# The first panel of the Up projections, one token tile at a time

**Profiler page.** The page is one execution under the profiler, slowest core; times in us unless marked ns, Lnnn a source line. Parts: engine busy times, 40 slices in busy tenths (PEclk is TensorE's granted clock), DMA queues, the critical chain, the costliest instruction groups (busy, mean ns, idle before and its releaser), DMA issues.

```text
span 2109.1 us, 34250 instructions
## 1 busy us (share of the span) xinstructions
PE 2056.8 (98%) x14836; PEld 1803.4 (86%) x14836; DVE 1439.3 (68%) x1674; ACT 1056.7 (50%) x1256; POOL 86.0 (4%) x97
## 2 busy tenths in 40 slices
PE   7899999999999999999999999999999999999998
PEld 6888888988888898997778889888889977788887
DVE  7976766567765764876667766567569576667764
ACT  4545654665653553555544455345435564444542
POOL 1000000000000000240000000000003100000000
PEclk9799999999999999999999999999999999999999
DMA  7245655435555665563402466555646533135663
GB/s 185 42 161 169 193 190 171 159 120 180 180 190 186 202 200 179 169 232 120 140 23 100 160 201 207 192 179 189 205 165 204 197 121 119 43 120 166 193 210 130
DMA packets 259789, 342.45 MB, mean 162 GB/s; under 512 B 23383, under 2 KB 169469, under 8 KB 259639
## 3 DMA queue, kind: packets, MB, share of 16 engines
q1 hardware_dynamic: 254272, 329.95, 48.3%
q0 software_dynamic: 2768, 9.08, 1.3%
q10 hardware_dynamic: 2599, 1.23, 0.5%
HBM read 338.14 MB, written 2.10 MB: 161 GB/s over the span
## 4 chain that ended last, share of the span: by engine, by line
PE 90%; DVE 7%; ACT 1%; issue 1%; DMA 0%; POOL 0%; ACTq 0%; DVEq 0%
PE trp L2152 16%; PE acc L2152 13%; PE acc L1982 12%; PE acc L1984 12%; PE acc L1983 12%; PE acc L1998 4%; PE trp L1982 2%; PE trp L1983 2%; PE trp L1984 2%; PE acc L2005 2%; PE acc L2047 1%; PE acc L2212 1%; PE acc L2590 1%; PE trp L2595 1%; PE acc L2595 1%
## 5 line engine op out<-in xcount | busy, mean ns | idle before, releaser
L1236 DVE TENSOR_TENSOR w_lo<-raw,w_hi 128x2048 fp32r<-128x2048 f32 (+1 forms) x312 | 705.2, 2262 | 372.5 <-ACT w_hi L739 370.6
L739 ACT ACTIVATE w_hi<-raw 128x2048 fp32r<-128x2048 f32 (+1 forms) x312 | 586.1, 1879 | 489.3 <-PE acc L1984 188.8
L2152 PE MATMUL trp<-xT,w_hi 128*128 128x512 f32 x960 | 228.3, 390 | 0.0
L2152 PEld LDWEIGHTS trp<-xT,w_hi 128*128 128x128 f32 x960 | 178.0, 188 | 35.4
L1982 PE MATMUL acc<-w_hi,hT_hi 128*128 128x512 f32 x528 | 205.6, 389 | 0.0
L1983 PE MATMUL acc<-w_lo,hT_hi 128*128 128x512 f32 x528 | 205.6, 389 | 0.0
L1984 PE MATMUL acc<-w_hi,hT_lo 128*128 128x512 f32 x528 | 205.5, 389 | 0.0
L1982 PE MATMUL acc<-xT,w_hi 128*128 128x256 f32 x704 | 199.7, 284 | 0.0
L1984 PE MATMUL acc<-xT,w_lo 128*128 128x256 f32 x704 | 199.4, 283 | 0.0
L1983 PE MATMUL acc<-xT,w_hi 128*128 128x256 f32 x704 | 199.4, 283 | 0.0
L2152 PE MATMUL acc<-xT,w_hi 128*128 128x512 f32 x768 | 182.6, 390 | 0.0
(11 more groups left out here) (436 smaller groups left out, 3370.5 us busy)
## 6 DMA issues: line engine op xcount, KB each, us to landing
raw<-in_ffn_w SPq DMA_DIRECT2D x184, 512.0 KB
raw<-in_w_in SPq DMA_DIRECT2D x60, 1024.0 KB
raw<-in_ffn_w_up SPq DMA_DIRECT2D x88, 512.0 KB
raw<-in_ffn_w SPq DMA_DIRECT2D x40, 1024.0 KB
raw<-in_ffn_w_down SPq DMA_DIRECT2D x20, 1024.0 KB
raw<-in_ssm_w_glu SPq DMA_DIRECT2D x16, 512.0 KB
raw<-in_kv_w SPq DMA_DIRECT2D x8, 1024.0 KB
raw<-in_w_branch_a SPq DMA_DIRECT2D x8, 1024.0 KB
```

Source lines behind the costliest of these rows:

```text
L739: A(w_hi[:, p % SPL, 0:kt, :], raw[:, p % RAW, 0:kt, :], ACT.Copy).then_inc(hi_ready, 1)
L1236: V_.tensor_tensor(w_lo[:, p % SPL, 0:kt, :], raw[:, p % RAW, 0:kt, :], w_hi[:, p % SPL, 0:kt, :].bitcast(F32), ALU.subtract).then_inc(lo_ ...
L2152: ins = mm(places(out[n // 2][:, n % 2]), weights[:, p % SPL, k, n * P:n * P + P], tokens_of(k0 + k), start=first and k == 0, stop=last an ...
```

**Timings so far.**

- time, median of 3: 2111.71 us
- profiled execution: 2110.89 us
- its span: 2109.1 us
- mean granted TensorE clock: 0.994
- TensorE (PE) busy: 2056.8 us (98%)
- VectorE (DVE) busy: 1439.3 us (68%)
- ScalarE (ACT) busy: 1056.7 us (50%)
- share of the chain that ended last: PE, DVE, ACT: 90%, 7%, 1%

**Reference program.**

```python
def conv_ffn(h, w_up, conv_w, conv_b, w_down):      # first block
    gu = h @ w_up
    g, u = gu[..., :D_FF], gu[..., D_FF:]
    ...                                             # causal conv of 3 on g
    return (jax.nn.silu(g) * u) @ w_down

def swiglu(x, w13, w2):                             # second block
    gate, up = jnp.split(x @ w13, 2, axis=-1)
    return (jax.nn.silu(gate) * up) @ w2

x = x + stick_breaking_attention(h, attn_w_q[j], k_shared, v_shared, attn_w_o[j])
x = x + conv_ffn(rms_norm(x, norm_ffn[layer]), ...)
...
x = layernorm(DN_ALPHA * x + y, ln_g[i, 1], ln_b[i, 1])
x = layernorm(DN_ALPHA * x + 0.5 * swiglu(x, ffn_w13[i, 1], ffn_w2[i, 1]), ln_g[i, 2], ln_b[i, 2])
```

**Change tried.** Ahead of the six Up projections the filling products are gone, and `turn_norm` only waits. A new `first_group` does the first group: it turns the first token tile, multiplies it with the leading part and the remainder of the first panel's weights (128 columns moving), turns the second tile and does the same for it, and then does the first panel's products with `xT_lo` and the second panel as before with 256 columns. ScalarE scales each turned 128 x 128 tile by itself, first tile first, and splits one panel of weights (`split_hi`) after this instead of ahead of it, or, for ffn0, likewise in the other order.

```diff
+            def tsplit(...):                        # ScalarE
+                if name in by_tile:
+                    for t in range(TT):
+                        for g in groups:
+                            if t == 0:
+                                act.wait_ge(sem("first_tile_turned"), 4 * by_tile[name] + g + 1)
+                            else:
+                                act.wait_ge(sem("turned"), 4 * tsplits[name] + g + 1)
+                            tr = trp[(4 * tsplits[name] + g) % TRP][:, :].rearrange("p (k t) -> p k t", k=2)
+                            for ins in scaled((2 * g, 2 * g + 1), slice(t * P, t * P + P), tr):
+                                ins.then_inc(sem("xhi_ready") if t else sem("first_tile_ready"), 1)
+                    return
...
-                gemm(f"down{f}", lambda j, u: None)
+                gemm(f"down{f}", lambda j, u: None, hold=f in (1, 3))
...
-            gemm("o", lambda j, u: None)
+            gemm("o", lambda j, u: None, hold=True)
             tsplit("ffn1", *gain_of("ffn1"))
+            split_hi(gemms["o"][-1][-1] + SPL)
...
                     dve.wait_ge(sem("xhi_ready"), 2 * n + 2)
+                    if name in by_tile:
+                        dve.wait_ge(sem("first_tile_ready"), 8 * by_tile[name] + 2 * g + 2)
...
                         pe.wait_ge(sem("xlo_ready"), 8 * tsplits[name])
+                    if name in by_tile:
+                        return
                     stay_warm(trp[3], 2)
...
+            def turn_tile(name, t):
+                for g in range(4):
+                    if g % 2 == 0:
+                        pe.wait_ge(sem("xn_ready"), XN * norms[name] + (t + 1 if g == 0 or t == 0 else XN))
+                    if t:
+                        pe.wait_ge(sem("first_tile_ready"), 8 * by_tile[name] + 2 * g + 2)
+                    bank = trp[(4 * tsplits[name] + g) % TRP]
+                    for k in range(2):
+                        ins = nc.tensor.transpose(bank[:, (2 * k + t) * P:(2 * k + t + 1) * P], xn[:, t, (2 * g + k) * P:(2 * g + k + 1) * P], ident)
+                    ins.then_inc(sem("turned") if t else sem("first_tile_turned"), 1)
+
+            def first_group(name, xname):
+                u = place(name, 0)
+                out = A4(u)
+                p, q = gemms[name][0]
+                at, half = 8 * tsplits[xname], 8 * by_tile[xname]
+                claim(u)
+
+                def leading(ready, base, p, tok):
+                    for k in range(PK):
+                        kk = panels[p][2] + k
+                        pe.wait_ge(sem(ready), base + kk + 1)
+                        for w in (w_hi, w_lo):
+                            for n in range(4):
+                                mm(out[:, n, tok], w[:, p % SPL, k, n * P:n * P + P], xT_hi[:, kk, tok],
+                                   start=kk == 0 and tok.start == 0 and w is w_hi and n % 2 == 0, stop=False, skip_group_check=True)
+
+                def rest(p):
+                    for k in range(PK):
+                        kk = panels[p][2] + k
+                        pe.wait_ge(sem("xlo_ready"), at + kk + 1)
+                        for n in range(4):
+                            ins = mm(out[:, n], w_hi[:, p % SPL, k, n * P:n * P + P], xT_lo[:, kk, :], start=False, stop=kk == KT - 1, skip_group_check=True)
+                    ins.then_inc(panel_used, 1)
+
+                turn_tile(xname, 0)
+                pe.wait_ge(lo_ready, p + 1)
+                leading("first_tile_ready", half, p, slice(0, P))
+                turn_tile(xname, 1)
+                leading("xhi_ready", at, p, slice(P, SEQ))
+                rest(p)
+                pe.wait_ge(lo_ready, q + 1)
+                leading("xhi_ready", at, q, slice(0, SEQ))
+                rest(q)
...
                 for j in range(11):
-                    if j in MERGED:
+                    if j == 0:
+                        first_group(f"up{f}", xname)
+                    elif j in MERGED:
                         merged(f"up{f}", j)
```

More of the change, by code:

```diff
@@ L483, in build @@
             ["glu", "down0", "o", "down1"] + [n for i in range(DEPTH) for n in (f"down{2 + 2 * i}", f"wo{i}", f"down{3 + 2 * i}")])}
+        by_tile = {n: i for i, n in enumerate(
+            ["ffn0", "ffn1", "final"] + [n for i in range(DEPTH) for n in [f"ln1_{i}"] + [f"ln2_{i}"] * (i < DEPTH - 1)])}
         shifted = {f"ln{j}_{i}": 3 * i + j for i in range(DEPTH) for j in range(3)}
@@ L755, in tsplit, with scaled @@
                 to_hi = to[:, :, 0, :]
+                def scaled(ks, tok, tr):
+                    for k in ks:
+                        v = tr[:, k % 2, tok]
+                        if bias is None:
+                            yield A(to_hi[:, k, tok], v, ACT.Copy, scale=gain[:, k:k + 1])
+                        else:
+                            yield A(to_hi[:, k, tok], v, ACT.Identity, scale=gain[:, k:k + 1], bias=bias[:, k:k + 1])
+                if name in by_tile:
[3 more added lines that the diff above has]
+                                act.wait_ge(sem("first_tile_turned"), 4 * by_tile[name] + g + 1)
+                            else:
+                                act.wait_ge(sem("turned"), 4 * tsplits[name] + g + 1)
[3 more added lines that the diff above has]
+                    return
                 for g in groups:
@@ L966, in _ @@
                 A(hbuf[:, 1, t], A2(u)[:, t, PN // 2:PN], ACT.Sigmoid).then_inc(sem("glu_gate"), 1)
+            tsplit("ffn0", *gain_of("ffn0"))
             split_hi(gemms["glu"][3][1] + SPL)
-            tsplit("ffn0", *gain_of("ffn0"))
             ffn(0)
@@ L1022, in _ @@
                 A(xT_hi[:, 4 * j:4 * j + 4, :], A4(u), ACT.Copy).then_inc(sem("ohi_ready"), 1)
-            gemm("o", lambda j, u: None)
+            gemm("o", lambda j, u: None, hold=True)
             tsplit("ffn1", *gain_of("ffn1"))
+            split_hi(gemms["o"][-1][-1] + SPL)
             ffn(1)
             tsplit("final", *gain_of("final"))
+            split_hi(gemms["down1"][-1][-1] + SPL)
             for i in range(DEPTH):
@@ L1213, in _ @@
                 tsplit(f"mixed_{i}", groups=range(2, 4))
-                gemm(f"wo{i}", lambda j, u: None)
+                gemm(f"wo{i}", lambda j, u: None, hold=True)
                 tsplit(f"ln1_{i}", *gain_of(f"ln1_{i}"))
+                split_hi(gemms[f"wo{i}"][-1][-1] + SPL)
                 ffn(3 + 2 * i)
@@ L1218, in _ @@
                     tsplit(f"ln2_{i}", *gain_of(f"ln2_{i}"))
+                    split_hi(gemms[f"down{3 + 2 * i}"][-1][-1] + SPL)
         @block.vector
```

**Estimate beforehand.** TensorE was taken to bound the kernel through the last Down product, normed tiles and first Up panel. Turning and products at 0.12 us end at 1925.9 against 1924.6: 1.3 us lost, six times, 8 us; forecast 2119 us, 2099 to 2138.

**Effect.** Change in run time: +0.15%.

The kernel now takes 2114.53 us against 2110.84 us before, each the median of 20 runs: a ratio of 1.0015 with a 95% interval of 1.0009 to 1.0021. It is slower, by some 3.7 us, less than 0.2%. One of the 20 runs after fell into a slow state (2275.24 us, granted clock 0.846 against 0.99 in the others); the ratio leaves it out, and the median without it is 2114.47 us. The profiled execution has a span of 2112.9 us, against 2109.1.

The account below looks back on a forecast made before the run.

Parts of the forecast that it names:

- the first tile can be turned at once and products begin 1.1 us later: Ahead of the first Up panel, without filling products and wait: first tile turned from 1914.1 to 1915.2, where products begin.
- a full weight load sets a floor, and that halving the columns saves next to nothing: In the first panel, 32 leading products become 64 of 128 columns, each still about 0.12 us, judged from fp32 passes.
- a product of 128 columns takes about 0.12 us again: In the first panel's leading products: 0.12 us each, so 3.84 us for each token tile's products.
- the 1.3 us of the forecast: At the last of six places: first panel ends at 1925.9 against 1924.6 before, 1.3 us lost.
- this loss comes six times: At all six places ahead of Up projections: 1.3 us lost at each, 8 us in all.
- ScalarE's later weight split stays off this path: Ahead of the Up projections: ScalarE's later weight split doesn't lengthen TensorE's chain; no size given.
- The rival with 0.06 us a product and 2098 us: First panel: load hides, 128 columns take half, second tile turned at 1917.4, panel ends 1922.4; kernel 2098 us; faster: chance 0.2.
- the worse case with 0.24 us a product and 2166 us: First panel: each product of 128 columns could cost 0.24 us, like two fp32 passes; kernel 2166 us; no chance of its own.

**Why the prediction was right, and a little too dark.**

The forecast was 2119 us, slower, within 2099 to 2138; measured were 2114.53 us. The direction and the mechanism held; the loss was 3.7 us and not 8.

The main cause: every fp32r product loads its 128 weight columns anew, and that load takes 0.11 us at the full clock, so that a product of 128 moving columns starts 0.11 us after the one before it, where one of 256 columns takes 0.12 us. Splitting 32 products into 64 adds 64 x 0.113 - 32 x 0.12 = 3.4 us at a place (the 32 of each tile took 3.59 and 3.63 us at the last one), and the filling and waiting that it replaces was worth only some 2.5 us (4.49 us from the first filling product to the first product, less 1.98 us that turning both tiles takes). The difference was measured as 0.83 us at that place and 0.06 to 1.12 us at the others, in sum 4.32 us, which covers the 3.8 us by which the span grew. Of the sum 0.44 us is a wait for ScalarE at two places, and not the price of the products.

That the weight load is the floor was shown by products added to the kernel: with 128 weight columns they take 0.109 us with 64 moving columns and 0.111 us with 192; with 64 weight columns and 64 moving ones they take 0.058 us. So the price goes with the weight columns and, up to 192, not with the moving ones; that it is their loading that takes the time is a reading of this, and the trace lists one load for every product. The Trainium skill, page "TensorE: Matmul & The Clock Gate", section "LDWEIGHTS (loading the stationary operand)", gives a load as the number of weight columns divided by 1.2, in ns, which makes an estimate of 107 for 128 columns and 53 for 64; the runs, with 109 to 111 and 58, agree nearly. The same page's section "Back-to-back issue gap" gives about 81 ns for a product of 128 columns in a stream of loads and products; for the fp32r products of this kernel the measured 0.111 us stands against it.

That the doubled products carry the loss, and not the other parts of the change, was shown by two runs. With the whole panel's products left at 256 columns, and filling products in the wait, the kernel with ScalarE's new order of scaling and splitting takes 2109.19 us against 2110.34. With only half the panel's products split it takes 2107.71 against 2110.36.

Point by point:

- That the first tile can be turned at once and products begin 1.1 us later: right. They began 1.02 us later, 3.47 us sooner than before.
- That a full weight load sets a floor, and that halving the columns saves next to nothing: right, but with some luck in how it was got. The prediction drew it from two groups of fp32 passes, with mean times of 0.156 us (128 weight columns, 64 moving) and 0.013 us (32 weight columns, 16 moving). They differ in both counts, so they can't tell which one sets the price. The mean of 0.156 us also mixes two clocks. The timeline of the kernel before tells them apart:

```profile
51.06 3.68 PE L2242 MATMUL trp<-xn,BT 128*128 128x64 f32 x32
54.58 1.92 PE L2226 MATMUL acc<-cst,Bm 128*128 128x128 f32 x16
...
63.95 12.64 PE L2242 MATMUL trp<-xn,BT 128*128 128x64 f32 x64 [2.17 <-issue]
```

  The first 32 of these passes start every 0.110 us (51.06 to 54.58) at a granted clock of 1.00, the last 64 every 0.196 us, mostly at 0.50. The price of 0.11 us, for a pass, could be read there before the change was run.
- That a product of 128 columns takes about 0.12 us again: this is the term that was mis-sized. It measured 0.113 us, over 64 products 7.22 us in place of 7.68, which is 0.46 us a place and 2.8 us in all. Turning the first tile took 1.02 us and the second 0.96 us, not 1.1 each, another 0.22 us. Against this, the panel's end before was taken 0.16 us too late: 1924.59 is from the chain, while the timeline has the next product start at 1924.43. Together this brings the 1.3 us of the forecast near the 0.83 us measured at the last place.
- That this loss comes six times: nearly. The places differ, from +0.06 us where the second tile comes late to +1.12 us where TensorE also waits for ScalarE; the prediction took the last place for all. Their mean is 0.72 us.
- That ScalarE's later weight split stays off this path: right for the split that was moved. With it kept, and the products left at 256 columns behind filling ones, the kernel took 2109.19 us against 2110.34. But at two places another split, still running when the first tile was turned, held TensorE up for 0.17 and 0.27 us.
- The rival with 0.06 us a product and 2098 us, and the worse case with 0.24 us a product and 2166 us, did not come about. A price of 0.058 us was measured, but with 64 weight columns. The 0.24 us was called that of two fp32 passes; two at the mean of 0.156 us would be 0.31.
- What the prediction didn't see: the filling products that the change drops had a use. With both them and the early products gone, TensorE idled 2.3 to 3.1 us at the places, the granted clock fell in two of six, and the kernel took 2112.26 us against 2110.36. The change doesn't pay this, since its early products take the place of the filling ones.

**What to carry to other kernels.**

Where each product loads its own 128 weight columns and takes hardly longer than that load (here 0.12 us against 0.11), a product is worth splitting along the moving columns only as far as its halves run in time that would be idle anyway: count how many fit before the awaited operand comes (here some 20 of 32), and leave the rest whole. Splitting half the panel gained 2.7 us (2107.71 against 2110.36; the six places account for 1.8 us of it) where splitting all of it lost 3.7. Before filling products are taken out, look at what else keeps TensorE at work in that wait. And before a price is taken from the mean of a group, look at its timeline and at the granted clock within it.

**What the runs showed of the hardware that was not expected.**

The granted clock can fall though TensorE has products without a gap. In the run with the three added rows it was 1.00 through 3.5 us of products with 64 moving columns and 1.9 us of products with 64 weight columns, and 0.68 in the row behind them; the first place shows it lower still, in windows of the last two rows there:

```profile
181.60:183.50 1.90, 1.90 (x34) 0.96 0.92 260
183.50:190.40 6.90, 6.90 (x34) 0.52 0.22 78
190.40:196.00 5.60, 5.60 (x34) 1.00 0.00 0
```

0.52 of full is close to the lower of the clock's two levels, 1.2 GHz. The 32 products with 192 columns took 6.87 us there, where at the full clock they take 3.55. Over the six places the three rows took 74.9 us, where at the full clock they would take 6 x 8.9 = 53.5 us; this lengthened that run beyond what all three theories had forecast. The row with 192 columns alone, behind products of 256 columns, left the clock at 1.00, and so did the change's own rows with 128 columns:

```profile
1918.10:1922.70 4.60, 4.60 (x41) 1.00 0.01 2
1922.70:1926.30 3.60, 3.60 (x34) 1.00 0.02 5
```

At two of the six places the clock fell earlier. At the second one the windows over the rows with 64 moving columns and with 64 weight columns read:

```profile
501.40:505.30 3.90, 3.90 (x34) 0.86 0.37 127
505.40:508.70 3.30, 3.30 (x33) 0.50 0.97 303
```

Here the clock fell before any product with 64 weight columns had run. What that second row adds was not taken apart, and why the places differ stays open.
